# HGRN2 level scores: levels 1 and 2, 3 and 4, 5 and 6 each in one visit of TensorE, queries of even and odd levels in two buffers

## The diff under test

`q_step` no longer changes the queries in place: the queries of odd levels are in `qd` and those of even levels in `x0`, and each step reads one and writes the other, multiplying the odd blocks and copying the even ones. VectorE makes the queries of levels 0 and 1 at the start, and those of level m + 2 once the scores of level m are done. The hooks join the levels in pairs: the visits are after parts 2, 4 and 6 of the third tile and part 0 of the fourth.

```diff
+        def qdec(m):
+
+            return qd[:] if m % 2 else x0[:, PAD:PAD + T]
...
-                                            query = x1[:, PAD + t0_:PAD + t0_ + 64] if lv < 0 else qd[:, t0_:t0_ + 64]
+                                            query = x1[:, PAD + t0_:PAD + t0_ + 64] if lv < 0 else qdec(lv)[:, t0_:t0_ + 64]
...
-                            own = ({}, {2: (level_scores((-1, 0)),),
-                                        **{lv + 2: (level_scores((lv,)),) for lv in range(1, 6)}},
-                                   {0: (level_scores((6,)),), 2: (rows,), 5: (states_u,), 7: (outputs,)})
+                            own = ({}, {2: (level_scores((-1, 0)),), 4: (level_scores((1, 2)),), 6: (level_scores((3, 4)),)},
+                                   {0: (level_scores((5, 6)),), 2: (rows,), 5: (states_u,), 7: (outputs,)})
...
                             def q_step(m):
 
-                                w = paired(qd[:], m)
-                                tt(w[:, :, 1, :], w[:, :, 1, :], folded(m, 0), M)
+                                new, old = paired(qdec(m), m), paired(qdec(m - 1), m)
+                                tt(new[:, :, 1, :], old[:, :, 1, :], folded(m, 0), M)
+                                e.tensor_copy(new[:, :, 0, :], old[:, :, 0, :])
...
-                            tt(qd[:], x1[:, PAD:PAD + T], t3[:, 0:T], M)
+                            tt(qdec(0), x1[:, PAD:PAD + T], t3[:, 0:T], M)
                             e.drain().then_inc(vs["lev"], 1)
                             e.sem_inc(vs["qk"], 1)
+                            q_step(1)
+                            e.drain().then_inc(vs["lev"], 1)
                             for lv in range(LEVELS):
                                 e.wait_ge(ps["score"], scorec(l, h, lv + 2))
-                                q_step(lv + 1)
-                                e.drain().then_inc(vs["lev"] if lv + 1 < LEVELS else vs["kw"], 1)
+                                if lv + 2 <= LEVELS:
+                                    q_step(lv + 2)
+                                    e.drain().then_inc(vs["lev"] if lv + 2 < LEVELS else vs["kw"], 1)
```

## The computation

```python
def body(s, inp):                                   # _hgrn2_chunked
    qc, kc, vc, gc = inp
    b = jnp.cumsum(gc, axis=2)
    inter = jnp.einsum('bhtk,bhkv->bhtv', qc * jnp.exp(b), s)
    diff = b[:, :, :, None, :] - b[:, :, None, :, :]
    decay = jnp.exp(jnp.where(mask[:, :, None], diff, -jnp.inf))
    a = jnp.einsum('bhtk,bhsk,bhtsk->bhts', qc, kc, decay)
    intra = jnp.einsum('bhts,bhsv->bhtv', a, vc)
    ...
# in each layer
cols = jnp.split(h @ w_in, ...)                     # the projections of every head
o = jnp.concatenate([head norms of the three groups]) * jax.nn.silu(z)
y = x + gate[:, None, :] * (o @ w_out)
```

## Baseline

| what | value |
|---|---|
| time, median of 3 runs | 2353.13 us (2352.44 to 2353.47) |
| time of the profiled execution's span | 2351.4 us |
| TensorE busy | 2296.5 us, 98% |
| VectorE, ScalarE, GpSimd busy | 1283.2 us (55%), 753.7 us (32%), 938.6 us (40%) |
| chain that ended last, share of line L722 / L1087 | 72% / 2% |
| L722, three groups of 4928 matmuls of 260 columns | 1419.9 + 1393.3 + 1390.7 us busy (overlapping) |
| TensorE idle before L1087 until VectorE's drain at L1948 | 2.8 us in 15 waits |

### Its profile

One profiled execution on the slowest core, in us unless ns is written; L12 is line 12 of the kernel. 1 busy time (PEld: TensorE's weight loads), 2 busy tenths in 40 slices (PEclk: granted clock), 3 DMA queues, 4 the chain that ended last, 5 costly groups with the idle time before them and its releaser, 6 DMA issues.

```text
span 2351.4 us, 50350 instructions
## 1 busy us (share of the span) xinstructions
PE 2296.5 (98%) x21251; PEld 2174.7 (92%) x21251; DVE 1283.2 (55%) x2499; ACT 753.7 (32%) x1219; POOL 938.6 (40%) x668
## 2 busy tenths in 40 slices
PE   5899999999999999999999999999999999999998
PEld 3799999999999999998888999999999999999998
DVE  5465666677776333442127566567767744345444
ACT  2243332333333333421114333233333333334111
POOL 2143343444333444453333333343333344346552
PEclk8999999999999999999999999999999999999999
DMA  9972333555554434368887233355554434433443
GB/s 365 352 230 76 92 92 109 156 155 155 155 155 123 114 102 110 101 194 257 247 283 215 74 92 92 92 155 155 156 158 106 125 98 109 116 95 109 109 120 107
DMA packets 473482, 347.22 MB, mean 148 GB/s; under 512 B 18701, under 2 KB 417513, under 8 KB 471937
## 3 DMA queue, kind: packets, MB, share of 16 engines
q1 hardware_dynamic: 473258, 344.02, 49.9%
HBM read 312.07 MB, written 32.09 MB: 146 GB/s over the span
## 4 chain that ended last, share of the span: by engine, by line
PE 90%; DVE 4%; DMA 3%; DVEq 1%; issue 1%; ACT 1%; POOL 1%; SPq 0%; ACTq 0%; POOLq 0%
PE pj L722 72%; PE mx L728 3%; DMA rows<-in_w_ada 2%; PE mx L1087 2%; PE mx L1113 2%; PE mx L843 1%; PE mx L1101 1%; PE mx L809 1%; PE pj L1220 1%; PE mx L1065 1%; PE mx L1115 1%; PE mx L1105 1%; DVE t L1598 1%; PE mx L990 1%; DMA rows<-in_x_prompt 1%
## 5 line engine op out<-in xcount | busy, mean ns | idle before, releaser
L722 PE MATMUL pj<-hh,whi 128*128 128x260 f32 x4928 | 1419.9, 288 | 7.9 <-DVE hl L1598 7.6
L690 POOL TENSOR_TENSOR wlo<-raw,whi 128x512 fp32r<-128x512 f32 x632 | 893.0, 1444 | 1311.7 <-ACT whi L1302 1311.7
L722 PE MATMUL pj<-hl,whi 128*128 128x260 f32 x4928 | 1393.3, 283 | 0.0
L722 PE MATMUL pj<-hh,wlo 128*128 128x260 f32 x4928 | 1390.7, 282 | 0.0
L722 PEld LDWEIGHTS pj<-hh,whi 128*128 128x128 f32 x4928 | 929.4, 189 | 52.5 <-issue 47.1
L722 PEld LDWEIGHTS pj<-hl,whi 128*128 128x128 f32 x4928 | 929.1, 189 | 0.0
L722 PEld LDWEIGHTS pj<-hh,wlo 128*128 128x128 f32 x4928 | 928.6, 188 | 0.0
L1302 ACT ACTIVATE whi<-raw 128x2048 fp32r<-128x2048 f32 x158 | 302.9, 1919 | 252.0 <-PE pj L722 174.2
L1302 ACT ACTIVATE xv<-pj 128x260 f32<-128x260 f32 x188 | 64.7, 383 | 388.0 <-PE pj L722 387.8
L1598 DVE SCALAR_TENSOR_TENSOR o<-pj,mod,t 128x260 f32<-128x260 f32 (+1 forms) x56 | 24.6, 480 | 231.1 <-PE pj L722 215.5
L1302 ACT ACTIVATE t<-t 128x520 f32<-128x520 f32 (+1 forms) x125 | 78.9, 631 | 170.9 <-DVEq L1852 124.3
(11 more groups left out here) (304 smaller groups left out, 2329.8 us busy)
## 6 DMA issues: line engine op xcount, KB each, us to landing
raw<-in_w_in SPq DMA_DIRECT2D x256, 512.0 KB, 5.3
raw<-in_w_out SPq DMA_DIRECT2D x64, 512.0 KB, 5.5
lev<-in_w_ada SPq DMA_DIRECT2D x90, 256.0 KB, 4.9
rows<-in_w_ada SPq DMA_DIRECT2D x22, 1024.0 KB, 12.1
lev<-in_w_ada SPq DMA_DIRECT2D x39, 512.0 KB, 6.0
out<-ss SPq DMA_DIRECT2D x32, 512.0 KB
xv<-in_w_ada SPq DMA_DIRECT2D x25, 512.0 KB, 5.8
y_kept<-o SPq DMA_DIRECT2D x2, 4160.0 KB, 15.9
```

What stands on the lines that cost most here:

```text
L690: last = e.tensor_tensor((wlo_third if t == 2 else wlo[:, par, :])[:, cs], w[:, cs], high_of(t)[:, cs].bitcast(F32), ALU.subtract)
L722: last = e.matmul(pj[:, 2 * par + b, 0:HALF], w[:, par, kb * P:(kb + 1) * P], x[:, kb, b * HALF:(b + 1) * HALF], start=(kb == 0 and m == 0 ...
```

## A guess before measuring

The prediction took TensorE, busy for 98% of the span, to bound the kernel. Its terms, -8.2 (joins) - 2.8 (idling) + 1 (query of level 6) + 5 (score rows) = -5 us, gave 2348.1 us, range 2343.0 to 2352.0.

## Measured

Run time went up by 0.61%.

The changed kernel takes 2367.73 us (2367.43 to 2367.96, 4 runs) against 2353.3 us (2352.44 to 2356.22, 4 runs): 14.4 us slower, ratio 1.0061, 95% interval 1.0049 to 1.0073. The forecast was 2348.1 us in a range of 2343.0 to 2352.0.

What follows compares the result with a forecast made beforehand.

Steps and rivals of the forecast that it cites:

- TensorE bounds the kernel, so each visit counts in full: Level scores lie between the projection's matmuls on TensorE, busy 98% of the span; each microsecond of a visit counts.
- Three joins save 0.34 us each in 8 heads, 8.2 us: On TensorE, a double visit costs 1.28 us, a single one 0.81; 24 joins at 0.34 us save 8.2 us.
- The 2.8 us of idling before level matmuls can go too: TensorE's idling before level matmuls, 2.8 us, can go because queries are now made one level ahead.
- A round of VectorE goes from 2.27 to about 2.64 us: Each query step on VectorE gains a copy, 0.37 us until the next start, lengthening a round from 2.27 to 2.64 us.
- From the scores of level 1 to the query of level 6, about 8.75 us, as TensorE; I allow 0.1 us a head: VectorE's three rounds and a step just meet TensorE's arrival at level 6, both about 8.75 us; 1 us allowed in all.
- The score rows end later, 0.6 us a head, 5 us in all: Transposes of `rows` wait for the last query step, its copy, one more mask and level 6: 5 us in all.
- The strongest way to the other side: stalls like that 1.25 us one hit the added copies and several steps of each chain, 2361 us: Stalls like the last query step's (1.25 us instead of 0.43), 0.8 us each, make TensorE wait 13 us more: 2361 us.
- a chance of 0.05 for slower: Chance given to the whole changed kernel being slower, beside 0.54 for faster by over 0.2% and 0.41 for within 0.2%.

## Afterwards

### Why the prediction was wrong

The main cause of the measured loss: in each HGRN2 head the added copies of VectorE meet GpSimd's subtractions for the low weights and are held there, that is, they take far longer than alone. 20 of the 56 copies took 1.32 to 1.38 us where the others took 0.29, some 21.5 us more in sum, and all 20 lay beside a subtraction; VectorE's chain to the queries and to the masked scores became late, and TensorE, which bounds the kernel, stood and waited for it in all 8 heads. With the copies taken out the kernel took 2346.5 us, with the copies in but GpSimd's work in these heads cut away 2347.2 us (the kernel before with that cut 2352.9 us), and with copies of 8 to 64 elements, 18 of them held all the same, 2363.3 us. The full change took 2367.7 us, the kernel before 2353.3 us.

The prediction had the change 5 us faster, with 2352.0 us as the slow end of its range. Its steps, each in short:

- *TensorE bounds the kernel, so each visit counts in full.* Right for the kernel before. The difference lies in the 8 spans from a head's first level matmul to the first transpose of `rows`: 141.2 us in sum before, 155.2 us after. But where TensorE waits for VectorE, a visit no longer counts: with the three joins of each head undone and all else of the change kept, one head that was followed through the traces took 19.40 us against 19.39, and the kernel 2368.6 us against 2367.7.
- *Three joins save 0.34 us each in 8 heads, 8.2 us.* Right in the main. With GpSimd quiet the joined kernel needs 16.65 us in most heads where the kernel before needs 17.55 us, 0.9 us of the 1.02 forecast, and 6.4 us less in the 8 heads together.
- *The 2.8 us of idling before level matmuls can go too.* Misread. The 2.8 us were waits of the weight loads, 0.3 us at most, and no wait of the matmuls themselves shows there. When GpSimd's work in these heads was cut from the kernel before, they went away and the 8 heads took only 0.8 us less (140.4 against 141.2 us). In the changed kernel they grew: to 12.6 us for the weight loads and from nothing to 10.5 us, in 14 waits, for the matmuls.
- *A round of VectorE goes from 2.27 to about 2.64 us.* Mis-sized in the harmless direction: 2.48 us.
- *From the scores of level 1 to the query of level 6, about 8.75 us, as TensorE; I allow 0.1 us a head.* This is the step that failed. It lets VectorE start this chain of query steps when the scores of level 1 are there. In the trace of the head followed, VectorE is not yet free then: the new query step of level 1 runs beside GpSimd and takes 2.5 us instead of 0.6, and the multiply for level 2 takes another 1.3 us instead of 0.43. So the step of level 3 began 2.5 us after the visit of levels 1 and 2 (313.07 against 310.57), though the scores of level 1 were done within 0.7 us of that visit's start. The cost to TensorE was 1.07 us before level 4 and 0.82 us before level 6 in that head, not 0.1.
- *The score rows end later, 0.6 us a head, 5 us in all.* The mechanism was right, the size too small: 0.97 us in the head followed, where the last copy was itself held for 1.1 us.
- *The strongest way to the other side: stalls like that 1.25 us one hit the added copies and several steps of each chain, 2361 us.* This is what happened, and it was worse than its price. The stall was no single event: in the trace of the kernel before, 12 of the 56 query steps took 1.09 to 1.26 us instead of 0.43, the last one of each of the 8 heads among them, and all 12 began inside one of GpSimd's subtractions. So a chance of 0.05 for slower was too low on what could be read beforehand. Not every step in GpSimd's 5.7 us pays: multiplies that began 0.12 to 0.15 us before the end of a subtraction kept their 0.43 us, four in the kernel before and seven in the changed one.

The prediction took the stall for a chance event and priced the copy from a row in which GpSimd was idle. Holds of the multiplies alone make no loss. With the copies gone the multiplies were still held (1.31 and 1.34 us) and the kernel was 6.6 us faster than before (134.0 us in the 8 heads), so the chain had spare time for most of those holds, and the copies used it up. How much is lost with held copies but free multiplies was not tried.

That the joining loses by itself was ruled out: with the visits single again, and the copies kept, the kernel took 2368.6 us, and with the visits joined and no copies 2346.5 us.

The Trainium skill, "SBUF — State Buffer", section "Who interferes with whom", says that VectorE and GpSimd share a pair of SBUF ports as an exclusive lock, taken by a VectorE instruction with two SBUF inputs while GpSimd reads SBUF and by a copy in a two-port mode, and that the loser blocks for the whole instruction of the other. The traces agree with that rule: beside GpSimd's subtractions, the held copies and multiplies of the query steps, all within SBUF, took 1.1 to 1.5 us, while two masked copies from PSUM kept their 0.91 us together. That it is a port was not measured here, only the hold.

### What to carry to other kernels

Before adding even a short step to VectorE's chain, lay GpSimd's timeline beside it: a copy of 0.29 us that met one of GpSimd's subtractions took 1.37 us, and making it 32 times shorter saved only 0.1 us of that. Count instructions there, not elements. When the change adds steps to a chain that the bounding engine waits for, one slow row among many fast ones may show the price of a place in time: ask what the other engines did there, and whether the new steps fall into it. And ask of an idle time, before it goes into a sum, whether matmuls or only weight loads stood.

### What the runs showed of the hardware

- A held step of VectorE ends just behind the boundary between two of GpSimd's instructions. Three subtractions in a row on GpSimd in the changed kernel:

```profile
306.01 1.72 POOL L694 TENSOR_TENSOR wlo<-raw,whi 128x512 fp32r<-128x512 f32 x1
307.70 1.47 POOL L694 TENSOR_TENSOR wlo<-raw,whi 128x512 fp32r<-128x512 f32 x1
309.13 1.33 POOL L694 TENSOR_TENSOR wlo<-raw,whi 128x512 fp32r<-128x512 f32 x1
```

  They ended at 307.73, 309.17 and 310.46; a multiply, a copy and a multiply of VectorE ended at 308.02, 309.32 and 310.74, so 0.29, 0.15 and 0.28 us behind, each by less than its own length elsewhere (0.43, 0.29 and 0.43 us). All 20 held copies of the changed kernel ended 0.15 to 0.16 us behind such a boundary. So about one dependent step got through for each subtraction, whatever its size.
- The size of the held step hardly counts: 8 elements 1.26 us (0.16 alone), 64 elements 1.28 us, 256 elements 1.37 us (0.29 alone).
- GpSimd pays too. In the kernel before, its 138 subtractions beside which VectorE had no instruction took 1.27 to 1.30 us; the others took 1.49 us in mean and up to 2.35 us. In sum the change altered little here, 893.0 us of busy time before and 886.6 us after for the same 632, as most of them lie beside other work of VectorE in both kernels.
